# Four token sums made by VectorE, and norm rows spread one operation to a step

## What was changed

VectorE makes the four token sums, in `sums_dve`, after it has split the second plain block's weights; ScalarE takes their high parts ahead of the first SiLU, and VectorE their low parts in one go. GpSimd waits for these low parts, does one row instead of two beside the plain blocks, and the other five rows in steps 3 to 12, one of a row's two operations after each step's hidden values. Half of `x` is parked at step 14 instead of 12.

```diff
-X_PARKED_AT = 12
+X_PARKED_AT = 14
 def ffn_all_act(k, e, _):
     tokens_turned_act(k, act)
-    sum_hi_act(k, act, 0)
+    for n in range(3):
+        sum_hi_act(k, act, n)
     plain_silu_act(k, act, 0)
     weight_hi_act(k, act, PLAIN, 0, 1, 2)
-    sum_hi_act(k, act, 1)
-    sum_hi_act(k, act, 2)
     difference_hi_act(k, act)
...
+ROWS_IN_PLAIN = 1
 def ffn_all_pool(k, e, _):
-    pool.wait_ge(S.tr_taken_act, 2 * KT)
-    pool.tensor_tensor(k.sums[:, 0], x[:, 0:4, b], x[:, 4:8, b], ALU.add).then_inc(S.sums_ready, 1)
...
-    pool.wait_ge(S.gate_ps, 2)
+    rows = k.lnrow_at[0]
+    pool.wait_ge(S.sums_split, 3)
     pool.wait_ge(S.rows_loaded, 16)
-    for t in range(2):
-        row_pool(k, e, k.lnrow_at[0], t)
+    for t in range(ROWS_IN_PLAIN):
+        row_pool(k, e, rows, t)
     for f in range(PLAIN, FT):
...
         pool.tensor_tensor(right, k.u2, right, ALU.mult).then_inc(S.hid_taken, 1)
-        if f - PLAIN + 2 < NT2:
-            row_pool(k, e, k.lnrow_at[0], f - PLAIN + 2)
+        t, beta = divmod(f - PLAIN - 1, 2)
+        t += ROWS_IN_PLAIN
+        if ROWS_IN_PLAIN <= t < NT2:
+            x = k.x[:, t, :]
+            if beta:
+                pool.tensor_tensor(x, x, rows[:, 1, :], ALU.add).then_inc(S.x_normed, 1)
+            else:
+                e.link(pool.tensor_tensor(x, x, rows[:, 0, :], ALU.mult))
...
+def sums_dve(k, dve):
+    S = k.S
+    a, b = TOKEN_HALVES
+    x = k.x_values
+    dve.wait_ge(S.tr_taken_act, 2 * KT)
+    dve.tensor_tensor(k.sums[:, 0], x[:, 0:4, b], x[:, 4:8, b], ALU.add).then_inc(S.sums_ready, 1)
+    dve.wait_ge(S.sums_ready, 1)
+    dve.tensor_tensor(k.sums[:, 1], k.sums[:, 0], x[:, 0:4, a], ALU.subtract).then_inc(S.sums_ready, 1)
+    dve.wait_ge(S.sums_ready, 2)
+    dve.tensor_tensor(k.sums[:, 2], x[:, 4:8, a], k.sums[:, 1], ALU.subtract).then_inc(S.sums_ready, 1)
+    dve.wait_ge(S.x_lo_ready, 2 * KT)
+    dve.tensor_tensor(x[:, 0:4, b], x[:, 0:4, a], x[:, 0:4, b], ALU.subtract).then_inc(S.sums_ready, 1)
...
 def ffn_all_dve(k, e, _):
     split_dve(k, e, 1)
+    sums_dve(k, dve)
     weights_combined_dve(k, dve, PLAIN, False)
     weights_combined_dve(k, dve, PLAIN, True)
-    sum_low_dve(k, dve, 0)
+    for n in range(3):
+        sum_low_dve(k, dve, n)
     plain_hid_dve(k, dve, 0)
     weight_low_dve(k, dve, PLAIN, 0, 1, 2)
-    sum_low_dve(k, dve, 1)
-    sum_low_dve(k, dve, 2)
     difference_low_dve(k, dve)
```

More of the change, by code:

```diff
@@ L3786, in ffn_all_act @@
     close_stats_act(k, e, NT2)
+ROWS_IN_PLAIN = 1
 def ffn_all_pool(k, e, _):
     pool, S = e.eng, k.S
-    a, b = TOKEN_HALVES
-    x = k.x_values
-    pool.wait_ge(S.tr_taken_act, 2 * KT)
-    pool.tensor_tensor(k.sums[:, 0], x[:, 0:4, b], x[:, 4:8, b], ALU.add).then_inc(S.sums_ready, 1)
[L3795 to L3800, removed]
-    pool.wait_ge(S.gate_ps, 2)
+    rows = k.lnrow_at[0]
+    pool.wait_ge(S.sums_split, 3)
     pool.wait_ge(S.rows_loaded, 16)
-    for t in range(2):
-        row_pool(k, e, k.lnrow_at[0], t)
+    for t in range(ROWS_IN_PLAIN):
+        row_pool(k, e, rows, t)
     for f in range(PLAIN, FT):
```

## What the kernel has to compute

```python
def _layernorm(x, g, b):
    mu = jnp.mean(x, axis=-1, keepdims=True)
    var = jnp.mean(jnp.square(x - mu), axis=-1, keepdims=True)
    return (x - mu) * lax.rsqrt(var + LN_EPS) * g + b

def _swiglu(h, w_gate, w_up, w_down):
    return (jax.nn.silu(h @ w_gate) * (h @ w_up)) @ w_down

x = _layernorm(DEEPNORM_ALPHA * x + gt1 * y, ln1_g, ln1_b)
x = _layernorm(DEEPNORM_ALPHA * x
               + gt2 * _swiglu(x * (1.0 + sc2) + sh2, w_gate, w_up, w_down), ln2_g, ln2_b)
```

## The kernel as it stood

| what | value |
|---|---|
| time, median of 3 runs | 3491.97 us (3491.17 to 3492.14) |
| profiled execution | 3488.15 us, span 3486.4 us |
| busy share of the span | PE 96%, PEld 80%, DVE 66%, ACT 28%, POOL 10% |
| chain that ended last | PE 74%, DVE 10%, PEld 6%, DMA 3%, issue 3% |
| plain blocks and first step, 2180 to 2246 us | PE busy 50.83 of 66.00 us, granted clock 0.87 |
| one VectorE operation of 128x1536, f32 (L3855) | 1.75 us |
| one row operation on GpSimd, 128x1024 (L3398, L3399) | 2.4 to 3.1 us |

### One profiled run, no edit

How to read it: one execution, slowest core, us unless ns; L and a number is a source line. 1 busy time by engine, 2 the same in 40 slices (tenths; PEclk the granted TensorE clock), 3 DMA queues, 4 the chain that set the end, 5 groups by cost and what they waited for, 6 DMA issues and landing times.

```text
span 3486.4 us, 57874 instructions
## 1 busy us (share of the span) xinstructions
PE 3340.7 (96%) x24216; PEld 2783.7 (80%) x24216; DVE 2295.3 (66%) x3224; ACT 988.1 (28%) x1937; POOL 362.3 (10%) x305
## 2 busy tenths in 40 slices
PE   8999999999999999999999999899999999999998
PEld 6777888877778888788888877799988686678886
DVE  4655777746557777676776766898845754874347
ACT  2243001222431002455455521333321204610021
POOL 0000000000000000003303400431100002402000
PEclk9999999999999999999999999999999999999999
DMA  4311454423114443210010041112221321022222
GB/s 177 112 40 49 190 193 165 155 92 111 41 49 189 182 171 146 112 38 4 33 61 4 4 175 61 49 61 91 73 103 62 129 95 37 1 96 98 97 97 85
DMA packets 53571, 324.69 MB, mean 93 GB/s; under 512 B 7196, under 2 KB 7708, under 8 KB 18760
## 3 DMA queue, kind: packets, MB, share of 16 engines
q1 hardware_dynamic: 30492, 220.50, 17.0%
q10 hardware_dynamic: 22828, 100.56, 8.0%
HBM read 302.56 MB, written 11.13 MB: 90 GB/s over the span
## 4 chain that ended last, share of the span: by engine, by line
PE 74%; DVE 10%; PEld 6%; DMA 3%; issue 3%; ACT 2%; POOL 1%; PEldq 1%; ACTq 0%; POOLq 0%; DVEq 0%; another core or an unknown queue 0%; SPq 0%
PE psum L586 20%; PE psum L587 19%; PE psum L588 19%; PE psum L2740 3%; DMA pieces_in<-pieces 2%; PEld psum L586 2%; PEld psum L588 2%; PEld psum L587 2%; PE psum L2733 2%; PE psum L1429 1%; PE psum L1413 1%; DVE x_mem L3044 1%; PE psum L1402 1%; PE psum L783 1%; PE psum L4158 1%
## 5 line engine op out<-in xcount | busy, mean ns | idle before, releaser
L586 PE MATMUL psum<-xt_operands,pieces_hi 128*128 128x512 f32 (+2 forms) x2224 | 831.6, 374 | 36.2 <-DVE pieces_lo L633 11.3
L587 PE MATMUL psum<-xt_operands,pieces_hi 128*128 128x512 f32 (+2 forms) x2224 | 820.4, 369 | 0.0
L588 PE MATMUL psum<-xt_operands,pieces_lo 128*128 128x512 f32 (+2 forms) x2144 | 793.1, 370 | 0.0
L586 PE MATMUL psum<-pieces_hi,xt_operands 128*128 128x512 f32 x1338 | 531.5, 397 | 15.3 <-DVE pieces_lo L633 10.6
L588 PE MATMUL psum<-pieces_hi,xt_operands 128*128 128x512 f32 x1338 | 524.1, 392 | 0.0
L587 PE MATMUL psum<-pieces_lo,xt_operands 128*128 128x512 f32 x1338 | 523.9, 392 | 0.0
L586 PEld LDWEIGHTS psum<-xt_operands,pieces_hi 128*128 128x128 f32 x2224 | 420.1, 189 | 111.3 <-issue 17.8
L587 PEld LDWEIGHTS psum<-xt_operands,pieces_hi 128*128 128x128 f32 x2224 | 420.6, 189 | 61.0
L588 PEld LDWEIGHTS psum<-xt_operands,pieces_lo 128*128 128x128 f32 x2144 | 404.8, 189 | 64.6
L643 DVE TENSOR_TENSOR pieces_lo<-pieces_in,pieces_hi 128x2048 fp32r<-128x2048 f32 x158 | 366.1, 2317 | 4.5
L600 DVE CAST pieces_hi<-pieces_in 128x2048 fp32r<-128x2048 f32 x158 | 196.7, 1245 | 221.6 <-DMA pieces_in<-pieces 126.8
(11 more groups left out here) (448 smaller groups left out, 5045.8 us busy)
## 6 DMA issues: line engine op xcount, KB each, us to landing
pieces_in<-pieces SPq DMA_DIRECT2D x210, 1024.0 KB, 4.8
x_mem<-ada ACTq DMA_DIRECT2D x28, 1024.0 KB, 4.8
arena<-ada ACTq DMA_DIRECT2D x20, 1024.0 KB, 4.8
arena<-mods ACTq DMA_DIRECT2D x10, 512.0 KB, 10.3
arena<-arena ACTq DMA_DIRECT2D x32, 128.0 KB, 3.9
xt_values<-arena ACTq DMA_DIRECT2D x8, 384.0 KB, 8.8
x_park<-x_mem ACTq DMA_DIRECT2D x1, 3072.0 KB, 13.9
o_park<-arena ACTq DMA_DIRECT2D x2, 1536.0 KB, 6.7
```

Source lines behind the costliest of these rows:

```text
L586: signal_later(k, pe.matmul(out, sh, mh, start=start, stop=False))
L587: signal_later(k, pe.matmul(out, sh, ml, start=False, stop=False))
L588: return pe.matmul(out, sl, mh, start=False, stop=stop)
```

## On the chip

The edit saved 0.85% of the run time.

The changed kernel took 3461.9 us (median of 4 executions, 3459.35 to 3466.24) against 3492.05 us before (4 executions): a ratio of 0.9915, 95% interval 0.9898 to 0.9933, a gain of 30.1 us. The profiled execution took 3466.24 us, span 3464.5 us.

What follows compares the result with a forecast made beforehand. TensorE was taken to bound the seven-product steps, VectorE the plain blocks before them. Terms of -12.5, -1.8, -4 and -6.5 were summed to -25; with 2 us left for waits, 3469 us, range 3463 to 3479.

Steps and rivals of the forecast that it cites:

- TensorE's stall in the plain blocks goes: Plain blocks: with the sums off GpSimd, the 14.5 us of three chain rows shrink to some 2 us: -12.5.
- The slow matmuls behind the stall go: Behind the plain blocks' stall: about nine TensorE matmuls at 0.43 us return to the usual 0.23: -1.8.
- VectorE's own sums, moved to it from GpSimd, are off the path: Behind the first split blocks: four sums add 7 us to VectorE, while TensorE still has over 20 us of plain products.
- The first step: With one row ahead of the steps, the 2.28 us wait and about 2 us of slow matmuls go: -4.
- The four long steps: Four steps with row pairs lose about 1.6 us of TensorE each; one operation a step ends that: -6.5.
- The reserve of 2 us for waits at the first product: First product: 2 us left for waits, since a row on GpSimd still falls beside the weight splits.
- The strongest rival: Single row operations cost like pairs, ten steps lose 2 us (+14), sums delay 7 us, clock loss stays: 3494 us; slower 0.02.

## Looking back

### Why the prediction was half right: mechanism and sign held, the size was too small

The prediction was 3469 us, a gain of 23, with a range from 3463 us; measured were 3461.9 us in four executions, and 3465.47 us in six later ones of the same kernel. The cause of the gain is the one named: GpSimd's operations on SBUF hold VectorE's up, for up to about their whole length, and in this stage TensorE ends up waiting. That was shown by giving the changed kernel back four GpSimd sums that nobody reads: nothing waits for them, and VectorE's short operations, 0.67, 0.34 and 0.61 us in the changed kernel, stretched to 7.14, 3.57 and 3.83 us again, as before the change, and the time rose to 3481.2 us. The stage, the changed feed-forward from its first matmul up to GpSimd's product for hidden block f = 9, took 182.4 us before; VectorE's making the sums, alone, shortened it by 14.6 us, spreading the rows, alone, by 11.2, and both together by 26.2.

A page of the Trainium skill bears on this, "SBUF — State Buffer", section "SBUF: two separate sides": GpSimd and VectorE share a port pair under an exclusive lock; of a GpSimd operation and a VectorE operation in a 2-port mode, or one with two SBUF inputs where GpSimd's reads SBUF, the one that starts first holds the pair for its whole length, and the other blocks. The traces agree for two SBUF inputs: of VectorE's operations beside a GpSimd row, the one that reads PSUM and SBUF took 0.95 us, its usual length (0.96 elsewhere), and the split with two SBUF inputs right behind it 2.23 us instead of 0.69. The 512-column cast that went from 0.34 to 3.57 us has one SBUF input; whether it ran in a 2-port mode no run here shows.

What failed is the size, in two terms of the sum: 2 us were kept in reserve for waits of TensorE at its first product, and there were none; and the row operations beside the steps were put at 10.5 us, 4 of them in the first step, and measured 11.65, with 6.59 in the first step. Step by step:

- **TensorE's stall in the plain blocks goes: -12.5 predicted, -12.92 measured.** VectorE's chain from its last low parts to TensorE's restart fell from 14.58 to 1.66 us.
- **The slow matmuls behind the stall go: -1.8 predicted, -1.64 measured.** Before, TensorE was busy for 2.10 of the stall's 14.6 us, and in the 3.7 us behind it the granted clock was 0.52, near the lower of its two levels (1.2 of 2.4 GHz); now it is 1.00.
- **VectorE's own sums, moved to it from GpSimd, are off the path: right.** They took four times 1.75 us, from 2194.2 to 2201.2, and TensorE was busy from 2190.3 to 2215.6 without a gap.
- **The first step: -4 predicted, -6.59 measured.** One row instead of two was to run ahead of the steps. The term was mis-sized, and for a wrong reason: it counted TensorE's wait of 2.28 us and some 2 us of slow matmuls behind it. With the sums alone moved the wait stayed and the slow matmuls did not come (granted clock 1.00), and the step was still 21.07 us long, as the 21.05 before: the slow matmuls had cost nothing there. VectorE set the step's length: three groups of its operations beside two rows took 11.45 us, in the changed kernel 4.41, so 7 us of blocking, not 4.
- **The four long steps: -6.5 predicted, -5.06 measured.** With one row operation a step lasts 14.6 us and TensorE has no gap, as forecast. The price of 1.6 us a step was TensorE's wait (16.5 less 14.80, from which the prediction took it, is 1.7). By GpSimd's products the four steps with a pair were 16.55 us apart, 2 us each over the 14.56 of the changed kernel; but the two steps behind them were only 12.15 and 14.06 us apart, with TensorE busy throughout, so VectorE and GpSimd made up 2.9 us there by which they had fallen behind TensorE, most of it in the first step (at whose end TensorE had begun 100 matmuls since the plain products, where the changed kernel has 85, 0.17 us apart).
- **The reserve of 2 us for waits at the first product: measured 0.** This is the step that failed most plainly. The weight splits beside GpSimd's one early row were held up as feared, 5.72 us for three instead of 1.98, but VectorE was through at 2215.33, before TensorE began its first product at 2215.44.

The terms thus come to 26.2 us instead of 23. The remaining 3.9 us of the 30.1 measured first are put down to scatter, and not to the change: the code ahead of the stage, which is the same, took up to 4.8 us more in one trace than in another, the kernel before ran from 3486.5 to 3499.6 us in 18 executions, and six further executions of the changed kernel gave a ratio of 0.9924 (0.9912 to 0.9936), a gain of 26.7 us. A range of -6 us around a forecast that stood on three times within 1 us of each other took that agreement for the whole scatter.

The strongest rival, that one row operation would hold VectorE up as much as a pair, did not come true, but the margin is thin: one row operation adds 2.22 us to three splits, and a step without one leaves VectorE idle for 2.24 us. Its price, 3494 us, was too low as well: ten steps that each lose 2 us are 20 us over a forecast in which these steps lose nothing, and 14 were added.

### What to carry to other kernels

Where a short VectorE operation shows several times its usual length in the chain of waits, look at what GpSimd runs in the same microseconds: a GpSimd operation can cost VectorE nearly its own length, even one whose result nobody reads, so a sum that takes VectorE 1.75 us can be cheaper there than 3.5 us on an idle GpSimd. Work that must stay on GpSimd belongs where VectorE idles, in pieces that hold it up for no longer than that: one operation of 2.85 us a step took 2.22 of 2.24 idle us here and was free, two cost 2 us. Size such a step by the time by which VectorE's operations are stretched, less the time that VectorE idles there (with a pair its busy time rose from 11.99 to 16.13 us, 4.1 us less 2.2 of idle time, and the step grew by 2), not by the wait that TensorE shows, and take the scatter from more executions than three.

### What the runs showed of the hardware that was not expected

A 2.28 us wait of TensorE at the same place was followed by slow matmuls in the kernel before (0.32 us apart, granted clock 0.60), and by full speed with the sums alone moved (0.17 us apart, clock 1.00); what TensorE had done earlier differed, with the 14.6 us stall in the one and none in the other. Why the clock fell in the one case was not tried.
